# The last projection tile of a decoder trunk, begun inside the tile before it, with its rotations divided by heads between GpSimd and VectorE

**Trace summary.** How to read it: one execution, slowest core, us unless ns; L and a number is a source line. 1 busy time by engine, 2 the same in 40 slices (tenths; PEclk the granted TensorE clock), 3 DMA queues, 4 the chain that set the end, 5 groups by cost and what they waited for, 6 DMA issues and landing times.

```text
span 1163.0 us, 13522 instructions
## 1 busy us (share of the span) xinstructions
PE 1028.5 (88%) x4782; PEld 747.8 (64%) x4782; DVE 696.8 (60%) x1106; ACT 505.4 (43%) x722; POOL 317.3 (27%) x496
## 2 busy tenths in 40 slices
PE   7999999976998998666999957999999999986997
PEld 4555555534866767544877835787777777755885
DVE  0222222235777787744666546998888888864663
ACT  1333223224332334034223136888787887752111
POOL 0122333331739993100011112223222232210000
PEclk9999999996998999777999988999999999998999
DMA  9000000001010001826100395999999999864421
GB/s 345 30 23 23 24 23 5 5 5 20 1 37 1 1 2 55 165 73 215 68 36 20 143 309 190 345 369 368 356 365 347 367 363 371 302 254 182 169 103 55
DMA packets 72028, 178.27 MB, mean 153 GB/s; under 512 B 22564, under 2 KB 30823, under 8 KB 71943
## 3 DMA queue, kind: packets, MB, share of 16 engines
q1 hardware_dynamic: 54448, 155.14, 37.7%
q0 software_dynamic: 9776, 16.94, 3.9%
q10 hardware_dynamic: 7734, 5.31, 1.8%
HBM read 162.46 MB, written 31.07 MB: 166 GB/s over the span
## 4 chain that ended last, share of the span: by engine, by line
PE 33%; DMA 11%; DVE 5%; issue 2%; ACT 2%; POOL 0%; SPq 0%; POOLq 0%; DVEq 0%; ACTq 0%
PE PS L1742 5%; PE PS L1740 5%; PE PS L1741 5%; DMA RQKV<-in_w_dram 4%; PE PS L1995 3%; DMA R<-in_w_dram 3%; PE PS L1997 3%; PE PS L1996 3%; PE PS L1469 2%; PE PS L1471 2%; PE PS L1470 2%; DMA y_scratch<-R,sm 2%; PE PS L1735 2%; DMA R<-xf_scratch,sm 1%; PE PS L1441 1%
## 5 line engine op out<-in xcount | busy, mean ns | idle before, releaser
L422 PE MATMUL PS<-R 128*128 128x480 f32 x336 | 138.7, 566 | 0.0
L1610 POOL DMA_INDIRECT y_scratch<-R,sm x32 | 48.4, 1514 | 228.7 <-ACT R L1627 221.5
L422 PEld LDWEIGHTS PS<-R 128*128 128x128 f32 x336 | 62.8, 190 | 66.2 <-issue 66.2
L704 ACT ACTIVATE R<-PS,small 128x128 f32<-128x128 f32 (+7 forms) x64 | 47.4, 741 | 119.2 <-DVE small L722 107.9
L799 PE MATMUL PS<-RQKV,R 128*128 128x128 f32 x576 | 77.2, 281 | 1.2 <-DVE R L750 1.2
L774 PE MATMUL PS<-RQKV 96*128 96x512 f32 (+3 forms) x192 | 76.1, 507 | 2.1 <-PEq L80 2.1
L1742 PE MATMUL PS<-R_r 128*128 128x512 f32 x192 | 75.8, 395 | 0.0
L1742 PE MATMUL PS<-RQKV_r,R_r 128*128 128x512 f32 x192 | 75.1, 391 | 0.0
L799 PEld LDWEIGHTS PS<-RQKV,R 128*128 128x128 f32 x576 | 71.6, 197 | 1.5 <-issue 1.4
L185 POOL TENSOR_TENSOR R<-R,small 128x768 f32<-128x768 f32 x15 | 27.1, 1809 | 157.8 <-DVE R L373 157.2
L1741 PE MATMUL PS<-RQKV_r 128*128 128x512 f32 x168 | 65.6, 391 | 0.0
(11 more groups left out here) (397 smaller groups left out, 2519.8 us busy)
## 6 DMA issues: line engine op xcount, KB each, us to landing
RQKV<-in_w_dram SPq DMA_DIRECT2D x84, 512.0 KB, 7.1
R<-in_w_dram SPq DMA_DIRECT2D x44, 512.0 KB, 6.3
RQKV<-in_w_dram SPq DMA_DIRECT2D x21, 1024.0 KB, 14.7
...
```

The source lines that it names most:

```text
L422: last = pe.matmul(zp[c], xT[t % 2][:, k * P:(k + 1) * P], win[:, k, c * ZC:(c + 1) * ZC], start=k == 0, stop=k == KD - 1)
L1610: pool.indirect_dma_start(y_d, bass.IndirectOffsetOnAxis(ap=to_[:, e - 2:e - 1], axis=0), yb[e % 2], None, bounds_check=2 * S - 1, oob_is_ ...
```

**Starting point.**

- median of 3 runs: 1165.27 us (1163.46 to 1167.36)
- the profiled execution: 1164.72 us
- its span, first to last instruction: 1163.0 us
- mean granted clock of TensorE: 0.956 of full speed
- busy: TensorE, VectorE, ScalarE, GpSimd: 1028.5, 696.8, 505.4, 317.3 us

**Computes.**

```python
z = rms_norm(h, ln1[i]) @ w_in[i]
...
q = (rms_norm(z_q, g_cq) @ w_uq).reshape(B, S, ATTN_HEADS, QK_DIM)
kv = (rms_norm(z_kv, g_ckv) @ w_ukv).reshape(B, S, ATTN_HEADS, NOPE_DIM + V_DIM)
k_nope, v = kv[..., :NOPE_DIM], kv[..., NOPE_DIM:]
k_r = jnp.broadcast_to(k_rope[:, :, None, :], (B, S, ATTN_HEADS, ROPE_DIM))
k = jnp.concatenate([k_nope, k_r], axis=-1)
q = rms_norm(q, g_qh)
k = rms_norm(k, g_kh)
q = jnp.concatenate([q[..., :NOPE_DIM], apply_rope(q[..., NOPE_DIM:], cos, sin)], axis=-1)
k = jnp.concatenate([k[..., :NOPE_DIM], apply_rope(k[..., NOPE_DIM:], cos, sin)], axis=-1)
```

**Modification.** The turn of tile 7 is taken apart. Its latents are squared and scaled in the turn of tile 6 (`latents`, `scale_latents`), its latent transposes stand in the midst of its own third input group (`c_transposes` in `z_mm`), its queries follow that group, and its keys follow the query transposes of tile 6. The key transposes of tile 6 come behind that, and ScalarE copies them out inside `heads(7)`, ahead of the key root (`between`). `c_out(7)` on VectorE stands between tile 6's key sum and key scaling, and waits until tile 6's keys are computed, since `cT` is one buffer. `rotate` takes a range of heads: for tile 7, GpSimd rotates heads 0 to 3 of queries and keys, and VectorE heads 4 to 7 (semaphores `q_high`, `k_high`), the queries between scaling them and summing the key squares, the keys at the end. TensorE's transposes of tile 7 wait for both halves. No computation is added or left out.

```diff
@@ -180,12 +180,13 @@
             eng.wait_ge(s[name], L[name])
 
-        def rotate(eng, name, t, n, gain, tmp, done):
-
-            link(eng, name, eng.tensor_tensor(n, n, gain.unsqueeze(1).broadcast_to((P, H, QK)), ALU.mult))
+        def rotate(eng, name, t, n, gain, tmp, done, a=0, b=H):
+
+            n, tmp, count = n[:, a:b, :], tmp[:, :, a:b, :], b - a
+            link(eng, name, eng.tensor_tensor(n, n, gain.unsqueeze(1).broadcast_to((P, count, QK)), ALU.mult))
             x1, x2 = n[:, :, NOPE:NOPE + 16], n[:, :, NOPE + 16:QK]
-            co = cos_sb[:, t, :].unsqueeze(1).broadcast_to((P, H, 16))
-            si = sin_sb[:, t, :].unsqueeze(1).broadcast_to((P, H, 16))
+            co = cos_sb[:, t, :].unsqueeze(1).broadcast_to((P, count, 16))
+            si = sin_sb[:, t, :].unsqueeze(1).broadcast_to((P, count, 16))
 
@@ -233,10 +234,10 @@
                     pool.tensor_copy(ZG[:, t, :], z[t % 2][:, O_SG:O_SSM]).then_inc(s["zg"], 1)
                     pool.wait_ge(s["q_scaled"], t + 1)
-                    rotate(pool, "pool", t, qn, gq_b, rt, "qn")
-                    if t + 1 < NT:
-                        pool.wait_ge(s["k_scaled"], t + 1)
-                        rotate(pool, "pool", t, kn, gk_b, rt, "kn")
+                    half = H if t + 1 < NT else H // 2
+                    rotate(pool, "pool", t, qn, gq_b, rt, "qn", 0, half)
+                    pool.wait_ge(s["k_scaled"], t + 1)
+                    rotate(pool, "pool", t, kn, gk_b, rt, "kn", 0, half)
 
@@ -273,7 +274,7 @@
                                    scale=stat[:, 8 + t:9 + t]).then_inc(s["z"], 1)
 
-                def heads(t):
+                def heads(t, between):
 
@@ -291,6 +292,7 @@
                                        kv[:, :, 0:NOPE], ACT.Square)
                     act.activation(sq[:, 512:512 + ROPE], zt[:, O_KR:O_SG], ACT.Square).then_inc(s["k_square"], 1)
+                    between()
                     act.wait_ge(s["k_stat"], t + 1)
@@ -304,30 +306,37 @@
                     z_out(0, c)
                 x_square(1)
-                for t in range(NT):
+                def latents(t):
                     zt = z[t % 2]
-
-                    if t >= 1:
-                        act.wait_ge(s["k_stat"], t)
                     act.activation(sq[:, 0:RQ], zt[:, 0:RQ], ACT.Square, accum_out=stat[:, 16 + t:17 + t])
...
                     act.activation(stat[:, 32:33], stat[:, 16 + t:17 + t], ACT.Sqrt, bias=eps[:, :], scale=1.0 / RQ)
                     rms(stat[:, 33:34], stat[:, 24 + t:25 + t], RKV, "c_rms")
+
+                for t in range(NT - 1):
+                    if t >= 1:
+                        act.wait_ge(s["k_stat"], t)
+                    latents(t)
                     if t + 2 < NT:
...
                     if t >= 1:
                         t_out(t - 1, tA, "kT_psum", KT, "kT")
-                    if t + 1 < NT:
-                        z_out(t + 1, 0)
-                        z_out(t + 1, 1)
-                    heads(t)
-                    if t + 1 < NT:
-                        z_out(t + 1, 2)
-                    else:
-                        act.wait_ge(s["zg"], NT)
-                        act.activation(R3[:, 4096:8192], R3[:, 4096:8192], ACT.Gelu_apprx_tanh).then_inc(s["gelu"], 1)
+                    z_out(t + 1, 0)
+                    z_out(t + 1, 1)
+                    if t == NT - 2:
+
+                        act.wait_ge(s["c"], NT - 1)
+                        act.wait_ge(s["z"], 3 * (NT - 1) + 2)
+                        latents(NT - 1)
+                    heads(t, lambda: None)
+                    z_out(t + 1, 2)
                     t_out(t, tA, "qT_psum", QT, "qT")
+                act.wait_ge(s["k_stat"], NT - 1)
+                heads(NT - 1, lambda: t_out(NT - 2, tA, "kT_psum", KT, "kT"))
+                act.wait_ge(s["zg"], NT)
+                act.activation(R3[:, 4096:8192], R3[:, 4096:8192], ACT.Gelu_apprx_tanh).then_inc(s["gelu"], 1)
+                t_out(NT - 1, tA, "qT_psum", QT, "qT")
                 act.activation(stat[:, 90:91], eps[:, :], ACT.Exp)
@@ -349,17 +358,30 @@
                 dve.wait_ge(s["rows_psum"], 1)
                 link(dve, "vecs", dve.tensor_copy(vecs[:, KD:], PS[:, 7, KD:NROWS]))
-                for t in range(NT):
+
+                def scale_latents(t):
                     zt = z[t % 2]
-
                     dve.wait_ge(s["c_rms"], t + 1)
...
                     dve.tensor_scalar(zt[:, 0:RQ], zt[:, 0:RQ], stat[:, 34:35], None, ALU.mult)
                     dve.tensor_scalar(zt[:, RQ:O_KR], zt[:, RQ:O_KR], stat[:, 35:36], None, ALU.mult).then_inc(s["c"], 1)
+
+                def c_out(t):
                     dve.wait_ge(s["c_psum"], t + 1)
+                    if t == NT - 1:
+                        dve.wait_ge(s["kv_psum"], t)
                     gains = vecs[:, ROWS["g_cq"][0]:ROWS["g_cq"][0] + 5].unsqueeze(2).broadcast_to((P, 5, P))
                     dve.tensor_tensor(cT.rearrange("p (k c) -> p k c", k=5), tB[:, 0:640].rearrange("p (k c) -> p k c", k=5),
                                       gains, ALU.mult).then_inc(s["cT"], 1)
+
+                for t in range(NT):
+                    zt = z[t % 2]
+
+                    if t < NT - 1:
+                        scale_latents(t)
+                        c_out(t)
+                    if t == NT - 2:
+                        scale_latents(NT - 1)
                     if t + 2 < NT:
@@ -373,11 +395,18 @@
                                       rq.rearrange("p (b h) -> p b h", b=2).unsqueeze(3).broadcast_to((P, 2, 4, QK)), ALU.mult).then_inc(s["q_scaled"], 1)
 
+                    if t == NT - 1:
+
+                        dve.wait_ge(s["q_scaled"], NT)
+                        dve.wait_ge(s["kn"], NT - 1)
+                        rotate(dve, "dve", NT - 1, qn, gq_b, rt, "q_high", H // 2, H)
                     dve.wait_ge(s["k_square"], t + 1)
...
                     link(dve, "dve", dve.tensor_reduce(sskr, sq[:, 512:512 + ROPE], AX.X, ALU.add))
                     dve.tensor_scalar(ssk, ssk, sskr, None, ALU.add).then_inc(s["k_stat"], 1)
+                    if t == NT - 2:
+                        c_out(NT - 1)
                     dve.wait_ge(s["k_rms"], t + 1)
@@ -390,7 +419,7 @@
                 dve.wait_ge(s["k_scaled"], NT)
                 dve.wait_ge(s["tables_loaded"], 16 * 6)
-                rotate(dve, "dve", NT - 1, kn, gk_b, sq[:, 0:256].rearrange("p (a h r) -> p a h r", a=2, h=H), "kn")
+                rotate(dve, "dve", NT - 1, kn, gk_b, rt, "k_high", H // 2, H)
 
@@ -410,6 +439,14 @@
                     last.then_inc(s["x_psum"], 1)
 
+                def c_transposes(t):
+                    pe.wait_ge(s["c"], t + 1)
+                    if t >= 1:
+                        pe.wait_ge(s["q_scaled"], t)
+                    for k in range(5):
+                        last = pe.transpose(tB[:, k * P:(k + 1) * P], z[t % 2][:, k * P:(k + 1) * P], ident[:, :])
+                    last.then_inc(s["c_psum"], 1)
+
                 def z_mm(t, c):
@@ -419,12 +456,16 @@
                         pe.wait_ge(s["z"], 3 * (t - 1) + c + 1)
                     for k in range(KD):
+                        if k == KD // 2 and t == NT - 1 and c == 2:
+                            c_transposes(NT - 1)
                         last = pe.matmul(zp[c], xT[t % 2][:, k * P:(k + 1) * P], win[:, k, c * ZC:(c + 1) * ZC],
...
                 def head_T(t, src, ready, psum):
                     pe.wait_ge(s[ready], t + 1)
+                    if t == NT - 1:
+                        pe.wait_ge(s["q_high" if ready == "qn" else "k_high"], 1)
                     for h in range(H):
@@ -443,23 +484,7 @@
                         pe.wait_ge(s["rows_loaded"], 16 * 6)
                         pe.transpose(PS[:, 7, 0:NROWS], rows_sb[0:NROWS, :], ident[0:NROWS, 0:NROWS]).then_inc(s["rows_psum"], 1)
-                for t in range(NT):
-                    zt = z[t % 2]
-                    if t + 1 < NT:
-                        z_mm(t + 1, 0)
-                    if t >= 1:
-                        pe.wait_ge(s["qT"], t)
-                        head_T(t - 1, kn, "kn", "kT_psum")
-                    pe.wait_ge(s["c"], t + 1)
-                    if t >= 1:
-                        pe.wait_ge(s["q_scaled"], t)
-                    for k in range(5):
-                        last = pe.transpose(tB[:, k * P:(k + 1) * P], zt[:, k * P:(k + 1) * P], ident[:, :])
-                    last.then_inc(s["c_psum"], 1)
-                    if t + 1 < NT:
-                        z_mm(t + 1, 1)
-                    if t + 2 < NT:
-                        x_in(t + 2)
+                def queries(t):
                     pe.wait_ge(s["cT"], t + 1)
@@ -468,23 +493,44 @@
                                              start=k == 0, stop=k == 2)
                     last.then_inc(s["q_psum"], 1)
+
+                def keys(t):
                     if t == 0:
...
```

(27 more changed lines are left out.)

2 lines of the change are left out of this document (1 added, 1 removed).

**Effect.** The kernel now needs 0.52% less time.

| | before | changed |
|---|---|---|
| median (8 runs each) | 1165.18 us (1160.75 to 1167.36) | 1158.19 us (1156.09 to 1161.74) |
| ratio, 95% interval | | 0.9948 (0.9932 to 0.9964) |
| the profiled execution | 1164.72 us | 1157.81 us |
| its span | 1163.0 us | 1156.1 us |
| last copy of keys ends, attention begins | 272.64, 273.72 | 266.19, 267.28 |

The ratio is 6.1 us of 1165.18 (4.2 to 7.9 by its interval); the two medians lie 7.0 us apart. The projection stage of the profiled execution ends 6.45 us earlier.

What follows compares the result with a forecast made beforehand. Bound: a chain through five engines at the projection stage's end. Gain 6.2 us: 8.0 from TensorE's order, 2.2 given back on VectorE, 0.4 because gelu ends last; forecast 1159.0 us, range 1155.5 to 1162.8.

Steps and rivals of the forecast that it cites:

- TensorE's order: End of projection: reordered groups on TensorE start tile 7's value copy at 250.87 instead of 258.89, 8.0 us earlier.
- The rotation on VectorE: Tile 7's query heads 4 to 7, rotated before the key sum: 2.1 us added ahead of key root and gelu.
- Gelu ends the tail: End of projection: gelu ends at 262.34, after tile 7's query transposes, and so ends last; 0.4 us gained.
- GpSimd's halves: GpSimd's rotation of half of tile 7's heads: keys taken as 3.5 us, done at 262.3, off the path.
- rival of full contention: Tile 7's divided rotations: each half takes as long as the whole did; gain 4.4 us, 1160.8 us; chance 0.15.
- The division buys nothing: Tile 7's rotations: division shortens what gelu covers, while VectorE's half lengthens gelu's wait; 2.2 us given back on VectorE.
- I count a shift in full: Barrier after projection: an earlier end of the last copy, 272.64 before, moves all later stages equally; 6.2 us.
- clock rivals: Start of attention: full clock returns sooner, 1157.0 us, chance 0.10; or half clock lasts longer, 1170 us, chance 0.03.
- signs of being wrong: TensorE waiting for GpSimd in the last two transpose groups; a pause mid input group; a later stage changed over 1 us.

Runs made afterwards that it cites:

- e11: Changed kernel with tile 7's latent transposes behind its third input group instead of in its midst; one execution, last copy ends at 267.32 us against 266.19.
- e8: Changed kernel with gelu of 4096 columns replaced by a copy of one column; one execution, last copy ends at 264.70 us against 266.19.
- e1: Changed kernel without the division: GpSimd rotates all heads of tile 7's queries, VectorE all of its keys; ratio 0.9861 to the kernel before.
- e3: Kernel before with only the division of tile 7's rotations added, its order unchanged; ratio 0.9976 to the kernel before.
- e5: Changed kernel with the division removed and two chained ScalarE copies added as delay at the projection stage's end; ratio 0.994 to the kernel before.
- e7: Changed kernel with three chained ScalarE copies added as pure delay at the projection stage's end; ratio 0.9917 to the kernel before.

**Why the prediction came out, step by step.**

By the ratio the time moved by 6.1 us where 6.2 was forecast, and the median of 1158.19 us is 0.8 below the forecast of 1159.0. That is closer than its steps deserve.

- **TensorE's order.** Queries of tile 7 at 242.47 forecast, 242.68 measured; value copy at 250.87, 251.06. This whole execution is 0.2 us later from 235.69 on. No wait stands in the midst of the input group. Right, and e11 shows what the place of the transposes is worth.
- **The rotation on VectorE: mis-sized.** "I take 2.1 us" was the step; it took 2.72, because its second instruction waits for GpSimd. And the key sum behind it, which I carried over at 2.03 us, took 1.07 (255.93 to 257.00), because by then GpSimd runs nothing that shuts it out. The 2.03 contained a wait for GpSimd that I took for work. The two errors, 0.6 us one way and 1.0 the other, nearly cancel, and the key root stood at 257.00, forecast 257.11. That is luck.
- **Gelu ends the tail.** It ends at 262.24 (forecast 262.34), the query copy starts right behind it, and TensorE's query transposes were done at 258.5. e8 shows that it is the bound, and by how little.
- **GpSimd's halves.** 3.28 us (253.21 to 256.49) and 3.2, forecast 3.5, off the path. The rival of full contention did not occur: each waits for single instructions of the other, not throughout.
- **The division buys nothing.** e1 and e3 show it costs 1.3 and 1.4 us in its stage.
- **"I count a shift in full": the step that failed.** In the profiled executions it came out by a balance: attention 1.4 us longer, the state stage 1.8 shorter, the last stage 0.1 shorter. e5 and e7 show that a shift of 1.4 or 2.0 us at this place can change the whole by 9 us one way or by 3.6 the other, by the ratios. My clock rivals looked only at the start of attention, which behaves as in the kernel before (0.50 over its first 8 us in both). The late dips stand in the trace of the kernel before, and no term or rival of the prediction was about them. That 6.1 is so near 6.2 is in part luck: with 2.0 us of delay added (e7) the changed kernel measured 9.7 us faster than before.
- **The signs of being wrong.** One of the three came in full and one in part. A stage behind the projection changed by over 1 us (attention and the state stage both did), which is the step above. And TensorE waits for GpSimd ahead of one of the last two groups of transposes (256.59, 4.69 us). That sign was set too wide: the group ends 3.7 us before gelu does and holds nothing up, and the last group waits for ScalarE.

What stays open is why the clock falls behind TensorE's stop of 2.0 us in one execution and not in another. Starts at 264.4, 265.8, 266.0, 268.8 and 269.6 had no dip, starts at 265.2, 267.0, 267.3, 267.5, 268.4, 273.7, 276.7 and 277.4 had two; no rule can be read from that. The start itself is not fixed by the code: up to the last copy of keys e7 is the changed kernel, and yet it ended that copy 0.47 us earlier. No run shortened the stop itself, which would be the next thing to try.
